# Five state buffers, an earlier z chunk and an earlier state weight in a hybrid decoder layer (8 cores)

## The chip, the cores and the metric

The kernel runs on the 8 cores of one Trainium2 chip. Every core does the same program on its own prompt sequence and its own 16 sample sequences; no core waits for another. The metric is the device time of the slowest core in microseconds (us). PE is TensorE, DVE VectorE, ACT ScalarE, POOL GpSimd and SP SyncE, which here only issues DMA transfers.

## The reference, cut to what matters

One layer of a conditioned decoder: a short-convolution head group and a Mamba-2 head group side by side, an output projection, a layer norm, and an MLP with a second layer norm. Each core has one prompt of 2048 tokens and 16 samples of one token. For the samples the Mamba-2 part is one step of the recurrence on a state of 16 heads x 64 x 128 floats (512 KB) each, which is read, changed and written back:

```python
proj = jnp.einsum('bld,dk->blk', u, w_in)
gb, gc, hv, z, xbc, dt_raw = jnp.split(proj, cuts, axis=-1)
xbc_c = jax.nn.silu(causal_dwconv(xbc, ssm_conv_buf, ssm_conv_w)[0] + ssm_conv_b)
dt = jax.nn.softplus(dt_raw + dt_bias); a = -jnp.exp(a_log)
acs = jnp.cumsum(dta, axis=-1)                       # within a chunk of 128 tokens
lmat = jnp.exp(where(causal, acs[s] - acs[t]))       # decay between two tokens
decay_out = jnp.exp(acs[..., -1:] - acs)             # weight of a token in the chunk's state
# samples: state = state * exp(dt * a) + (dt * x) outer B ;  y = state . C
y = group_rms_norm((y + xh * d_skip) * jax.nn.silu(z), ssm_norm_w, SSM_GROUPS)
```

## The kernel before, in words

Each engine has its program, in a fixed order, and semaphores tie them together. The stages follow one another: modulation vectors and input (to about 110 us), the xBC projection with its convolution (`UNITS`, to about 180 us), **the sample stage** (about 180 to 290 us), sixteen chunks of the prompt's scan and short convolution (to about 600 us), the output projection with a layer norm, and the MLP with a layer norm.

The change is in the sample stage. In it run side by side:

- PE computes the prompt's z in 16 chunks of 128 tokens (`z_chunk(i)`, 16 matmuls 128x512 each), and ACT applies silu and stores each as 512 KB in an HBM scratch (`silu_z(i)`, `zscr<-s_R`). A tile may be filled when the store before the last has landed.
- PE spreads B and C of sample j over all partitions (`rows_j(j)`), from a row that ACT prepared (`row_j(j)`).
- POOL decays the state of sample j (`Stb * dAch`, line 1470). From sample 5 on it waits for the addition of sample j-1.
- DVE runs `sample(j)`: the outer product (samples 0 to 3 by DVE, later ones by ACT's `outer(j)`), the addition to the decayed state (`v_st` reaches `st_add(j)`), the product with C (`st_mul(j)`), and the reduction.
- SP runs a loop over j: it waits for the addition of sample j, issues the write of the state (`nss<-s_R`, line 1594), then waits for the product of sample j-1 and the landing of its write, and issues the read of state j+3 into the buffer that came free (`s_R<-sts`, line 1598). The states have four buffers. Three reads are issued early (line 1584), the fourth when the table `selh`, which shares its place, is done with (line 1589, 174 us).
- Between them the decays of the scan are prepared. DVE makes `W1` (dt * a and its negative), ACT its companion `W2` (the logarithm of dt); POOL copies each twice (lines 1461 and 1464, `l_w` counts to 4); PE makes the cumulative sums of `W1`; ACT copies them (`acs`, `Ecol`, `dec`: `ac_act` 2 to 4); DVE forms the state weight `wst` from them (a subtraction, `ac_dve` 5, ACT's exponential, `ac_act` 5, a product, `ac_dve` 6). PE forms the row sums in two halves (`sum_rows`, 32 small float32 matmuls each) in the PSUM bank in which the cumulative sums lay. ACT and DVE split them in bf16 parts (`split_rows`, `rest_rows`: `a_aa`, `v_aa`). POOL then loads `SEL` and the first adaLN weights behind the decay of sample 5.

The next stage, the scan, takes over the places of the state buffers: `xTb`, `Lh`, `xdtw` with `CBm`, and `Mq` lie at the offsets 0, 1024, 2048 and 3072, the scaled conv tile `cB[0]` at 12804. So chunk 0 waits there for the last writes of the states (`d_nss`).

Of the kernel before, what the change touches and what calls it, by code (L numbers as in the profile page):

```python
# [9 lines left out]
ALU = mybir.AluOpType  # L10
# [3 lines left out]
NS = 16  # L14
# [23 lines left out]
def mm(pe, out, pairs):  # L38

    last = None  # L40
    for i, (l, m) in enumerate(pairs):
        last = pe.matmul(out, lhsT=l, rhs=m, start=(i == 0), stop=(i == len(pairs) - 1))  # L42
    return last
# [6 lines left out]
def build_program():  # L50
# [34 lines left out]
    with ExitStack() as es:  # L85
# [67 lines left out]
        d_xin = [sem(f"d_xin{i}") for i in range(4)]  # L153
        d_st = [sem(f"d_st{i}") for i in range(4)]
        d_nss = [sem(f"d_nss{i}") for i in range(4)]
        d_out = sem("d_out")
# [57 lines left out]

        Stb = [r2f(i * 1024, 1024).rearrange("p (k n) -> p k n", n=128) for i in range(4)]
        selh = r2f(3072, 1024)
# [89 lines left out]
        def pe_program(pe):  # L306
# [78 lines left out]
            mm(pe, pb[6][:, 0:256], [(mle, W1[:, :, 0, 0:16])]).then_inc(p_prep, 1)  # L385
            mm(pe, pb[6][:, 256:512], [(ones, W1[:, :, 0, 0:16])]).then_inc(p_prep, 1)
            pe.wait_ge(l_w, 4)
            pe.wait_ge(ac_act, 4)
            pe.wait_ge(ac_dve, 5)
            sum_rows(0)  # L390
            z_chunk(3)
            rows_j(2)
# [262 lines left out]
        def act_program(act):  # L655
# [139 lines left out]
            for c in range(17):  # L795
# [51 lines left out]
                if c < 16:  # L847
                    k = c // 2
                    if c == 0:
                        act.wait_ge(d_nss[0], 64)  # L850
                    else:
                        act.wait_ge(v_sadd, 2 * c)
                        act.wait_ge(p_po, 2 * c)
                        A(Sbf, Sst).then_inc(a_sbf, 1)
# [12 lines left out]
                    if c == 0:  # L867
                        act.wait_ge(d_nss[1], 64)
                    exps(0)
# [9 lines left out]
                    exps(2)  # L879
                    act.wait_ge(v_pf, 2 * c + 2)  # L880
                    if c >= 2:
                        act.wait_ge(v_ymc, c - 1)
# [103 lines left out]
        def dve_program(dve):  # L986
# [104 lines left out]
            def sample(j):  # L1091
                St = Stb[j % 4]
                bj = pb[4 + j % 2]
# [7 lines left out]
                if j < NOLD:  # L1101
                    if j == 0:
                        dve.wait_ge(sm_dve, 5)
                    dve.wait_ge(p_bcj, j + 1)
                    tt(T1v, Bv, xv, ALU.mult).then_inc(v_st, 1)
                    dve.wait_ge(v_st, 4 * j + 1)
                else:
                    dve.wait_ge(a_ou, j - NOLD + 1)
# [19 lines left out]
            sample(0)  # L1128
            dve.wait_ge(ac_act, 4)
            tt(wst, acs, pb[6][:, 256:512], ALU.subtract).then_inc(ac_dve, 1)  # L1130
            dve.wait_ge(ac_act, 5)
# [24 lines left out]
            for c in range(17):  # L1156
# [47 lines left out]
                if c < 16:  # L1204
                    dve.wait_ge(a_xt, c + 1)
                    if c == 0:
                        dve.wait_ge(ac_dve, 6)
                        dve.wait_ge(d_nss[2], 64)
                    if c >= 1:
# [205 lines left out]
        def pool_program(pool):  # L1415
# [44 lines left out]
            for i in (1, 2):  # L1460
                pool.tensor_copy(out=W1[:, :, i, :], in_=W1[:, :, 0, :]).then_inc(l_w, 1)
            pool.wait_ge(ac_act, 1)
            for i in (1, 2):
                pool.tensor_copy(out=W2[:, :, i, :], in_=W2[:, :, 0, :]).then_inc(l_w, 1)
            pool.wait_ge(sm_act, 5)
            for j in range(NS):
                if j > NOLD:
                    pool.wait_ge(v_st, st_add(j - 1))
                pool.wait_ge(d_st[j % 4], 16 * (j // 4 + 1))
                pool.tensor_tensor(out=Stb[j % 4], in0=Stb[j % 4], in1=bc(dAch[:, :, j].unsqueeze(2), [128, 8, 128]), op=ALU.mult).then_inc(l_sd, 1)  # L1470
                if j == 5:
# [6 lines left out]
            for c in range(17):  # L1478
# [14 lines left out]
                def weight_scores(q):  # L1493
# [3 lines left out]
                    if c == 0 and q == 0:  # L1497
                        pool.wait_ge(d_nss[3], 64)
                    if c >= 1:
# [70 lines left out]
        def sp_program(sp):  # L1570
# [11 lines left out]
            sp.dma_start(out=selh[0:16, :], in_=selh_d).then_inc(d_selh, 16)  # L1582
            for j in range(3):
                sp.dma_start(out=flat(Stb[j]), in_=sts_d[j]).then_inc(d_st[j], 16)
# [3 lines left out]
            sp.wait_ge(p_prep, P_DTX)  # L1588
            sp.dma_start(out=flat(Stb[3]), in_=sts_d[3]).then_inc(d_st[3], 16)
            sp.dma_start(out=nscp_d, in_=nscp_sb[:].rearrange("p a b -> p (a b)")).then_inc(d_out, 16)  # L1590
            sp.dma_start(out=nscs_d, in_=nscs_sb[:].rearrange("p a b c -> p (a b c)")).then_inc(d_out, 16)
            for j in range(NS):
                sp.wait_ge(v_st, st_add(j))
                sp.dma_start(out=nss_d[j], in_=flat(Stb[j % 4])).then_inc(d_nss[j % 4], 16)
                if 1 <= j and j + 3 < NS:
                    sp.wait_ge(v_st, st_mul(j - 1))
                    sp.wait_ge(d_nss[(j - 1) % 4], 16 * ((j - 1) // 4 + 1))
                    sp.dma_start(out=flat(Stb[(j + 3) % 4]), in_=sts_d[j + 3]).then_inc(d_st[(j + 3) % 4], 16)
            for c in range(16):
# [29 lines left out]
            sp.wait_ge(d_out, 176)  # L1629
            for i in range(4):  # L1630
                sp.wait_ge(d_nss[i], 64)

# [104 lines left out]
```

## Time and profile before

| | us |
|---|---|
| runs | 1249.6, 1243.72, 1249.24 (median 1249.24) |
| profiled execution | 1243.22 |
| its span, slowest core (2) | 1241.7 |
| spans of the eight cores | 1231.7 to 1241.7 |
| granted TensorE clock, mean, core 2 | 0.964 of full |
| busy, share of the span | PE 87%, DVE 61%, ACT 45%, POOL 27% |

All rows below are of core 2, the slowest. Times in them are us from the start of the span. A timeline row has the start, the time in us, engine, source line, operation, tiles and count; in brackets is the engine's idle time before it and what ended that. Many operations go through helpers, so one line number (L42, L656, L988) stands for many uses, and the shape, the tile and the time tell which it is.

### The profile page before, as it was taken

Reading aid. Unit: us, or ns where it says so; the run is one execution under the profiler, and the core shown is the slowest. Engines: PE = TensorE matmul, PEld = TensorE weight load, DVE = VectorE, ACT = ScalarE, POOL = GpSimd, SP = SyncE. Lnnn points to the kernel's source line nnn. Section 1 sums busy time; section 2 is a strip of 40 time slices with the busy share of each in tenths; the row PEclk is TensorE's granted clock in tenths of the full one; section 3 lists DMA queues with packets and bytes.
Section 4 is the critical chain, followed back from the end, with each engine's and each line's share of the span. In section 5 each row is a group of like instructions: output and inputs, shape, how many; then the busy total and the mean of one; then the engine's idle time right before and its main releaser. Section 6 shows DMA issues by size and latency. Waiting matters only on the chain.

```text
span 1241.7 us, 21182 instructions; the slowest of 8 cores (1231.7 to 1241.7 us)
## 1 busy us (share of the span) xinstructions
PE 1075.6 (87%) x6984; PEld 538.5 (43%) x7097; DVE 753.8 (61%) x1053; ACT 561.7 (45%) x944; POOL 329.3 (27%) x358
## 2 busy tenths in 40 slices
PE   0079987887999998989699999999999999999964
PEld 0035434333555554545344444444444444444443
DVE  1089976667888888888425557444344444434685
ACT  0077783664666666666326566201300330033565
POOL 1122113334556556545222230000000000001431
PEclk9999997987999999999799999999999999999986
DMA  9991033997556764422730040422222222221123
GB/s 233 235 189 26 1 87 105 260 300 162 90 92 102 111 112 78 77 55 50 244 134 1 1 85 1 69 36 50 35 35 35 35 44 42 34 35 20 51 85 136
DMA packets 32697, 110.91 MB, mean 89 GB/s; under 512 B 4112, under 2 KB 6800, under 8 KB 31104
## 3 DMA queue, kind: packets, MB, share of 16 engines
q0 software_dynamic: 17952, 48.18, 24.8%
q1 hardware_dynamic: 12336, 52.99, 13.3%
q10 hardware_dynamic: 2304, 8.39, 2.0%
q8 instruction: 60, 0.98, 0.3%
q14 instruction: 45, 0.37, 0.1%
HBM read 128.88 MB, written 28.83 MB: 127 GB/s over the span
## 4 chain that ended last, share of the span: by engine, by line
PE 55%; DVE 18%; DMA 10%; issue 9%; ACT 7%; POOL 1%; DVEq 0%; ACTq 0%; SPq 0%; POOLq 0%
PE PS L42 53%; DVE s_R L996 11%; ACT s_R L656 6%; DVE s_R L988 5%; DMA s_WR<-w_ada 5%; DMA nss<-s_R 3%; DMA s_R<-sts 1%; DMA s_U<-woutb 1%; PE PS L547 1%; DVE s_U L993 1%; DVE s_U L988 1%; PE PS L457 1%; POOL s_R L1470 0%; ACT s_small L656 0%; ACT s_U L656 0%
## 5 line engine op out<-in xcount | busy, mean ns | idle before, releaser
L42 PE MATMUL PS<-s_R,s_WR 128*128 128x512 bf16 (+2 forms) x2967 | 529.2, 334 | 6.8 <-DVE s_R L988 1.7
L42 PEld LDWEIGHTS PS<-s_R,s_WR 128*128 128x128 bf16 x3024 | 253.6, 98 | 279.0 <-issue 5.8
L42 PE MATMUL PS<-s_U,s_WR 128*128 128x512 bf16 (+1 forms) x1413 | 276.6, 342 | 24.6 <-ACT s_R L656 10.7
L656 ACT ACTIVATE s_U<-PS 128x512 f32<-128x512 f32 (+1 forms) x171 | 83.6, 509 | 307.7 <-PE PS L42 303.3
L996 DVE SCALAR_TENSOR_TENSOR s_R<-PS,s_mod,s_R 128x512 f32<-128x512 f32 (+1 forms) x168 | 121.3, 724 | 145.3 <-PE PS L42 144.3
L656 ACT ACTIVATE s_R<-PS 128x1024 f32<-128x1024 f32 (+4 forms) x207 | 151.5, 756 | 87.6 <-PE PS L423 33.9
L42 PEld LDWEIGHTS PS<-s_U,s_WR 128*128 128x128 bf16 x1440 | 118.6, 98 | 146.3 <-issue 33.1
L988 DVE TENSOR_TENSOR s_R<-PS,s_U 128x512 bf16<-128x512 f32 (+1 forms) x160 | 91.5, 586 | 126.5 <-ACT s_U L656 126.1
L996 DVE SCALAR_TENSOR_TENSOR s_R<-s_R,s_vecs 128x1024 f32<-128x1024 f32 (+1 forms) x96 | 129.2, 1346 | 41.4 <-ACT s_R L656 37.0
L1501 POOL TENSOR_TENSOR s_R<-s_R 128x512 bf16<-128x512 f32 x64 | 101.8, 1593 | 126.1 <-DVE s_R L1215 75.0
L988 DVE TENSOR_TENSOR s_R<-PS,s_R 128x512 f32<-128x512 f32 (+1 forms) x150 | 107.4, 758 | 22.3 <-PE PS L42 15.3
L42 PE MATMUL PS<-s_R,s_U 128*128 128x512 bf16 (+1 forms) x484 | 107.1, 374 | 3.9 <-DVE s_R L996 2.8
L656 ACT ACTIVATE s_R<-s_R 128x512 f32<-128x512 f32 (+5 forms) x91 | 76.0, 841 | 60.8 <-DVE s_R L988 60.0
L1555 POOL TENSOR_TENSOR s_U<-s_U,s_R 128x512 f32<-128x512 f32 (+1 forms) x53 | 61.5, 1159 | 94.3 <-DVE s_R L996 93.6
L656 ACT ACTIVATE s_R<-s_R,s_vecs 128x1024 bf16<-128x1024 f32 (+1 forms) x64 | 73.3, 1148 | 25.2 <-DVE s_R L996 13.5
L988 DVE TENSOR_TENSOR s_R<-s_R 128x1024 f32<-128x1024 f32 (+5 forms) x56 | 63.7, 1160 | 27.7 <-POOL s_R L1470 18.5
L656 ACT ACTIVATE s_U<-s_R 128x512 bf16<-128x512 f32 (+1 forms) x72 | 41.1, 578 | 79.6 <-DVE s_R L996 54.8
L42 PEld LDWEIGHTS PS<-s_R,s_U 128*128 128x128 bf16 x496 | 45.8, 101 | 66.2 <-issue 20.8
L303 POOL DMA_DIRECT2D s_WR<-w_down x16 | 8.5, 529 | 219.0 <-PE PS L42 204.8
L42 PE MATMUL PS<-s_cTb,s_WR 128*128 128x17 bf16 x384 | 12.3, 173 | 58.7 <-DMA s_WR<-w_ada 58.7
L656 ACT ACTIVATE s_R<-s_U,s_vecs 128x512 f32<-128x512 f32 (+1 forms) x72 | 54.2, 761 | 13.6 <-DVE s_U L988 12.7
L996 DVE SCALAR_TENSOR_TENSOR s_R<-s_R,s_small,s_vecs 128x512 bf16<-128x512 f32 x32 | 55.0, 1759 | 2.2 <-ACT s_small L656 2.2
(162 smaller groups left out, 882.1 us busy)
## 6 DMA issues: line engine op xcount, KB each, us to landing
s_R<-x SPq DMA_DIRECT2D x8, 2048.0 KB, 19.5
s_WR<-w_in POOLq DMA_DIRECT2D x36, 256.0 KB, 10.6
s_R<-sts SPq DMA_DIRECT2D x16, 512.0 KB, 7.8
zscr<-s_R ACTq DMA_DIRECT2D x16, 512.0 KB, 8.0
nss<-s_R SPq DMA_DIRECT2D x16, 512.0 KB, 8.6
s_WR<-w_ada POOLq DMA_DIRECT2D x32, 256.0 KB, 7.6
s_R<-zscr SPq DMA_DIRECT2D x16, 512.0 KB, 4.1
s_WR<-w_up POOLq DMA_DIRECT2D x16, 512.0 KB, 5.2
```

The source lines that it names most:

```text
L42: last = pe.matmul(out, lhsT=l, rhs=m, start=(i == 0), stop=(i == len(pairs) - 1))
L303: pool.dma_start(out=slot(slot_m(b)).rearrange("p k c -> p (k c)"), in_=(w_up_d if kind == "u" else w_down_d)[q * 4 + n]).then_inc(d_w[slo ...
L457: last = pe.transpose(out=pbb[0][:, kx * 128:(kx + 1) * 128], in_=ymix[:, 8 + kx, ch], identity=identb[:])
L547: pe.matmul(pb[6][:, 0:n], lhsT=ones, rhs=lsum[:, 0:n], start=True, stop=True).then_inc(L["p_mean"], 1)
L656: A = lambda out, in_, func=AF.Copy, **kw: act.activation(out=out, in_=in_, func=func, **kw)
L988: return dve.tensor_tensor(out=out, in0=in0, in1=in1, op=op)
L993: return dve.tensor_scalar(out=out, in0=in0, scalar1=s1, scalar2=s2, op0=op0, op1=op1)
L996: return dve.scalar_tensor_tensor(out=out, in0=in0, scalar=s, in1=in1, op0=op0, op1=op1)
L1501: pool.tensor_tensor(out=Mq[q], in0=Lh[q % 2].rearrange("p (h t) -> p h t", t=128), in1=bc(CBm[c % 2][:, q // 2, :].unsqueeze(1), [128, 4, ...
L1555: pool.tensor_tensor(out=lsum[:, 0:n], in0=X1(0, t0, n) if kk == 1 else lsum[:, 0:n], in1=X1(kk, t0, n), op=ALU.add).then_inc(L["l_sum"], 1)
```

## The change

The states get a fifth buffer, at offset 12804 (over tables that are done with once `wst` is), and the buffers are put in another order, so that state 0 takes the place at 3072 with the later load, and states 1 to 3 the early ones. State 4's read is issued ahead of SP's loop, once `wst` and `W2` are made; in the loop state j+4 is read. The waits of the next stage for the buffers' last writes are regrouped. PE does `z_chunk(3)` ahead of the first row sums. DVE does the subtraction for `wst` inside `sample(0)`, ahead of the state's addition. POOL decays state 0 before it copies `W2`.

```diff
-        Stb = [r2f(i * 1024, 1024).rearrange("p (k n) -> p k n", n=128) for i in range(4)]
+        Stb = [r2f(o, 1024).rearrange("p (k n) -> p k n", n=128) for o in (3072, 0, 1024, 2048, 12804)]
+        n_st = lambda b: len(range(b, NS, 5))
...
+            z_chunk(3)
             pe.wait_ge(l_w, 4)
             pe.wait_ge(ac_act, 4)
             pe.wait_ge(ac_dve, 5)
             sum_rows(0)
-            z_chunk(3)
             rows_j(2)
...
-                        act.wait_ge(d_nss[0], 64)
+                        act.wait_ge(d_nss[1], 16 * n_st(1))
...
-                        act.wait_ge(d_nss[1], 64)
+                        act.wait_ge(d_nss[2], 16 * n_st(2))
...
                     act.wait_ge(v_pf, 2 * c + 2)
+                    if c == 0:
+                        act.wait_ge(d_nss[4], 16 * n_st(4))
...
             def sample(j):
-                St = Stb[j % 4]
+                St = Stb[j % 5]
...
                     tt(T1v, Bv, xv, ALU.mult).then_inc(v_st, 1)
+                    if j == 0:
+                        dve.wait_ge(ac_act, 4)
+                        tt(wst, acs, pb[6][:, 256:512], ALU.subtract).then_inc(ac_dve, 1)
                     dve.wait_ge(v_st, 4 * j + 1)
...
             sample(0)
-            dve.wait_ge(ac_act, 4)
-            tt(wst, acs, pb[6][:, 256:512], ALU.subtract).then_inc(ac_dve, 1)
             dve.wait_ge(ac_act, 5)
             tt(wst, wst, dtall, ALU.mult).then_inc(ac_dve, 1)
...
-                        dve.wait_ge(d_nss[2], 64)
+                        dve.wait_ge(d_nss[3], 16 * n_st(3))
...
-            pool.wait_ge(ac_act, 1)
-            for i in (1, 2):
-                pool.tensor_copy(out=W2[:, :, i, :], in_=W2[:, :, 0, :]).then_inc(l_w, 1)
             pool.wait_ge(sm_act, 5)
             for j in range(NS):
+                if j == 1:
+                    pool.wait_ge(ac_act, 1)
+                    for i in (1, 2):
+                        pool.tensor_copy(out=W2[:, :, i, :], in_=W2[:, :, 0, :]).then_inc(l_w, 1)
                 if j > NOLD:
                     pool.wait_ge(v_st, st_add(j - 1))
-                pool.wait_ge(d_st[j % 4], 16 * (j // 4 + 1))
-                pool.tensor_tensor(out=Stb[j % 4], in0=Stb[j % 4], in1=bc(dAch[:, :, j].unsqueeze(2), [128, 8, 128]), op=ALU.mult).then_inc(l_sd, 1)
+                pool.wait_ge(d_st[j % 5], 16 * (j // 5 + 1))
+                pool.tensor_tensor(out=Stb[j % 5], in0=Stb[j % 5], in1=bc(dAch[:, :, j].unsqueeze(2), [128, 8, 128]), op=ALU.mult).then_inc(l_sd, 1)
...
-                        pool.wait_ge(d_nss[3], 64)
+                        pool.wait_ge(d_nss[0], 16 * n_st(0))
...
-            for j in range(3):
+            for j in range(1, 4):
                 sp.dma_start(out=flat(Stb[j]), in_=sts_d[j]).then_inc(d_st[j], 16)
...
             sp.wait_ge(p_prep, P_DTX)
-            sp.dma_start(out=flat(Stb[3]), in_=sts_d[3]).then_inc(d_st[3], 16)
+            sp.dma_start(out=flat(Stb[0]), in_=sts_d[0]).then_inc(d_st[0], 16)
...
+            sp.wait_ge(ac_dve, 6)
+            sp.wait_ge(ac_act, 1)
+            sp.dma_start(out=flat(Stb[4]), in_=sts_d[4]).then_inc(d_st[4], 16)
             for j in range(NS):
                 sp.wait_ge(v_st, st_add(j))
-                sp.dma_start(out=nss_d[j], in_=flat(Stb[j % 4])).then_inc(d_nss[j % 4], 16)
-                if 1 <= j and j + 3 < NS:
+                sp.dma_start(out=nss_d[j], in_=flat(Stb[j % 5])).then_inc(d_nss[j % 5], 16)
+                if 1 <= j and j + 4 < NS:
                     sp.wait_ge(v_st, st_mul(j - 1))
-                    sp.wait_ge(d_nss[(j - 1) % 4], 16 * ((j - 1) // 4 + 1))
-                    sp.dma_start(out=flat(Stb[(j + 3) % 4]), in_=sts_d[j + 3]).then_inc(d_st[(j + 3) % 4], 16)
+                    sp.wait_ge(d_nss[(j - 1) % 5], 16 * ((j - 1) // 5 + 1))
+                    sp.dma_start(out=flat(Stb[(j + 4) % 5]), in_=sts_d[j + 4]).then_inc(d_st[(j + 4) % 5], 16)
```

## Rows read from the trace of the kernel before

**Rows 1.** Windows: start:end, length, busy us of each engine, clock, DMA share, GB/s

```profile
188.00:208.00 20.00, 12.90 (x67) 10.13 (x69) 10.91 (x10) 6.16 (x7) 7.57 (x4) 0.68 0.14 57
208.00:228.00 20.00, 18.33 (x76) 8.02 (x77) 18.56 (x16) 14.23 (x28) 3.92 (x3) 0.92 0.90 268
228.00:284.00 56.00, 48.52 (x231) 19.58 (x234) 35.57 (x30) 35.35 (x98) 19.80 (x14) 0.90 1.01 280
```

**Rows 2.** The chain that ended last, pieces between 228 and 285 us

```profile
229.97 13.30 DMA nss<-s_R
...
243.34 11.20 DMA s_R<-sts
...
277.10 7.06 DMA s_R<-sts
```

**Rows 3.** Waits from 180 to 300 us: total, times, longest us

```profile
POOL s_R L1470 <- DMA s_R<-sts: 49.6, 8, 18.2
```

**Rows 4.** Timeline of PE

```profile
182.52 3.04 PE L42 MATMUL PS<-s_R,s_cst 16*128 16x512 f32 x8
195.05 0.71 PE L42 MATMUL PS<-s_cst,s_R 128*96 128x128 f32 x2 [9.49 <-DVE s_R L988]
...
201.38 3.62 PE L42 MATMUL PS<-s_R,s_U 128*128 128x512 bf16 x15
...
205.97 0.46 PE L42 MATMUL PS<-s_cst,s_R 128*96 128x128 f32 x2
...
209.55 3.62 PE L42 MATMUL PS<-s_R,s_U 128*128 128x512 bf16 x15
```

**Rows 5.** Timeline of POOL

```profile
183.37 1.16 POOL L1461 COPY s_R<-s_R 128x512 f32<-128x512 f32 x2 [8.31 <-DVE s_R L992]
185.94 1.16 POOL L1464 COPY s_WR<-s_WR 128x512 f32<-128x512 f32 x2 [1.40 <-ACT s_WR L656]
187.07 8.50 POOL L1470 TENSOR_TENSOR s_R<-s_R 128x1024 f32<-128x1024 f32 x4
```

**Rows 6.** Line 1470, the decays: ns min/median/max, first and last start

```profile
L1470 POOL TENSOR_TENSOR s_R<-s_R x16: 1900/1912/2885, 187.1 to 284.3; 128x1024 f32<-128x1024 f32 x16
```

**Rows 7.** Timeline of ACT

```profile
185.19 0.31 ACT L656 ACTIVATE s_R<-s_R 128x128 f32<-128x128 f32 x1
...
185.71 0.91 ACT L656 ACTIVATE s_R<-PS 128x256 f32<-128x256 f32 x3
...
201.64 1.02 ACT L656 ACTIVATE s_R<-PS 96x1024 bf16<-96x1024 f32 x1 [6.22 <-PE PS L42]
...
298.73 1.14 ACT L656 ACTIVATE s_R<-s_R,s_vecs 128x1024 f32<-128x1024 f32 x1
```

**Rows 8.** Timeline of DVE

```profile
189.07 2.85 DVE L988 TENSOR_TENSOR s_R<-s_R 128x1024 f32<-128x1024 f32 x1 [4.10 <-POOL s_R L1470]
...
194.50 0.41 DVE L988 TENSOR_TENSOR s_R<-s_R,PS 128x256 f32<-128x256 f32 x1
...
195.52 0.43 DVE L988 TENSOR_TENSOR s_R<-s_R 128x256 f32<-128x256 f32 x1 [0.61 <-ACT s_R L656]
...
224.56 1.23 DVE L988 TENSOR_TENSOR s_R<-s_R 128x1024 f32<-128x1024 f32 x1
...
228.68 1.23 DVE L988 TENSOR_TENSOR s_R<-s_R 128x1024 f32<-128x1024 f32 x1 [0.24 <-DVE s_R L1114]
...
288.96 1.22 DVE L1114 TENSOR_REDUCE s_R<-s_R 128x8 f32<-128x1024 f32 x1
```

**Rows 9.** SP's issues, and line 1589's time to landing

```profile
L1589 SPq DMA_DIRECT2D s_R<-sts x1: 327/327/327, 173.9 to 173.9; - x1
...
DMA to landing us min/median/max: 8.5/8.5/8.5
...
192.01 0.33 SPq L1594 DMA_DIRECT2D nss<-s_R  x1
```

**Rows 10.** Landing of all state reads (first row) and all state writes (second)

```profile
DMA to landing us min/median/max: 5.6/7.8/17.1
...
DMA to landing us min/median/max: 2.9/8.6/13.6
```

More of the change, by code:

```diff
@@ L153, in build_program @@
         d_xin = [sem(f"d_xin{i}") for i in range(4)]
-        d_st = [sem(f"d_st{i}") for i in range(4)]
-        d_nss = [sem(f"d_nss{i}") for i in range(4)]
+        d_st = [sem(f"d_st{i}") for i in range(5)]
+        d_nss = [sem(f"d_nss{i}") for i in range(5)]
         d_out = sem("d_out")
@@ L1629, in sp_program @@
             sp.wait_ge(d_out, 176)
-            for i in range(4):
-                sp.wait_ge(d_nss[i], 64)
+            for i in range(5):
+                sp.wait_ge(d_nss[i], 16 * n_st(i))
         with nc.Block() as block:
```

## The prediction

> **What bounds the kernel now.** I read the trace from the outside in. The windows of the stretch come first [rows 1]: the reader is to see that the sixteen DMA engines are nearly idle from 188 to 208 us (share 0.14), at 0.90 in the next 20 us, and full from 228 to 284 us (1.01, 280 GB/s). No compute engine is full in that last window: PE is busy 48.5 and DVE 35.6 of 56 us. The chain that ended last says the same: in that window it runs through writes of states, reads of states and, only between them, through the engines [rows 2]. The last read (sample 15's state) lands at 277.10 + 7.06 = 284.16 us. POOL's waits for the reads add up to 49.6 us [rows 3]. So from 228 us on the stage goes at the pace of its DMA traffic, and what matters is when that traffic begins, how much of it stands ahead of the last state, and how densely it runs.
>
> Why it begins late is on PE and DVE. The cumulative sums end at 182.52 + 3.04 = 185.56 us, and PE then stands for 9.49 us until the row sums start at 195.05 [rows 4]. What releases them is DVE's subtraction for `wst`, which ends at 194.50 + 0.41 = 194.91 us, because it is queued behind all of `sample(0)` [rows 8]. Its operand was ready at 185.71 + 0.91 = 186.62 us [rows 7]. After the pause PE runs the first row sums slowly: 16 pairs take 201.38 - 195.05 = 6.33 us, against 209.55 - 205.97 = 3.58 us for the second half, which ran at the full granted clock [rows 4]. The mean granted clock of 188 to 208 us was 0.68 [rows 1], that is, a good part of it at 1.2 and not 2.4 GHz, behind the idle stretch. ACT copies the rows out at 201.64 us [rows 7], DVE needs that copy before `sample(1)`, and only sample 1 lets SP ask for the fifth state: POOL's decay of sample 4 waits 18.2 us, the longest of its waits for a read [rows 3].
>
> **The change, step by step.** The times are of this one profiled execution.
>
> *POOL's order.* The copies of W1 end at 183.37 + 1.16 = 184.53 us [rows 5]. The exponential of the sample decays ends at 185.50 [rows 7]. State 0 now has the late load: its issue at 173.88 us plus 8.5 us is 182.4 us [rows 9], so it is there. Decay 0 starts at 185.55 and takes 1.90 to 1.91 us [rows 6]: it ends at 187.45, where before it ended at 187.07 + 1.9 = 188.98 [rows 5]. The two copies of W2 (1.16 us, [rows 5]) come behind it, and behind them queue decays 1 to 3 and, through `l_w`, the row sums on PE. DVE's state addition 0 will run beside those copies. Before, it ran beside decay 1 and took 2.85 us [rows 8], against 1.23 us for the same addition at 224.56 [rows 8]; the decay beside it took 2.89 us, the longest of its kind [rows 6]. I take the pair as run one after the other: both the copies and the addition are over by 187.45 + 1.16 + 1.23 = 189.85 us. Bounds: 188.6 (no slowing) and 190.3 (the addition takes 2.85 us again).
>
> *DVE's order.* The subtraction now ends at 186.62 + 0.06 + 0.41, about 187.1 us, before decay 0 is ready, so it is hidden by DVE's wait for POOL. Sample 0's multiplication and reduction follow the addition and end at 192.5; the product for `wst` (0.43 us, [rows 8]) ends near 193.0 instead of 195.95.
>
> *PE's order.* `z_chunk(3)` starts at 185.6 and takes 3.6 us (as in [rows 4]): it ends at 189.2, hidden under the wait for POOL's copies. The row sums start at about 189.9 instead of 195.05. PE has not been idle, so I price them at the full-clock 3.58 us [rows 4]: they end at 193.5 instead of 201.5. At the slow price of 6.33 us they would end at 196.2. ACT's copy thus starts at 193.6 instead of 201.64: **8.0 us** earlier, with 5.3 and 9.3 us as bounds. DVE's next stop (the remainder rows, then `sample(1)`) depends on this copy, and so do the row of sample 2 and the z tiles behind it; everything up to 228 us moves by this amount. The second row sums lose `z_chunk(3)` ahead of them, which is a microsecond or two to PE alone.
>
> *The fifth buffer.* State 4 is asked for when `wst` is done (193.0 us) instead of at iteration 1 of SP's loop. SP stands in that wait with the write of state 0 queued behind it, which before went out at 192.01 us [rows 9] and now goes out at about 193.4. That costs nothing: nothing needs this write before iteration 1, at about 198.5 us. Both transfers run in a stretch that was idle. Decay 4 may now fall beside DVE's addition 1, at a price of 0 to 2.85 - 1.23 = 1.6 us of DVE [rows 8], in a stretch that is not yet the bound. Afterwards each read is asked for one sample earlier, so one write (0.52 MB) fewer stands ahead of the last read. The added wait on ACT, for the write of state 14 ahead of chunk 0's conv scale, is covered: that activation ran at 298.73 us [rows 7], the last reduction began at 288.96 [rows 8], and a state write lands in 8.6 us (median, 13.6 at worst, [rows 10]), counted from about 5 us before that reduction. The other regrouped waits ask for earlier samples than before, or for sample 15 at the same place on POOL. They are priced at nothing.
>
> *The sum.* I count the DMA work up to the landing of state 15. Before, it was 0.14 x 20 + 0.90 x 20 + 56 = 76.8 us of full engines [rows 1]. After, I take off one write, 0.52 MB at 280 to 298 GB/s, 1.8 us, and 3.6 us for state 4's read and state 0's write, both done by 197.6. What remains, 71.4 us, starts at 197.6 us, when ACT's third z tile and the write of state 1 begin. With no gap the last state lands at 269.0; with the 0.10 of idle that the 20 us behind the start showed before [rows 1], at 271.0. I take 271, against 284.16: **13 us** earlier. With the shift alone it is 8. The other bound is where DVE has no stall at all: additions 4.12 us apart (224.56 to 228.68, [rows 8]), the first of them 8.0 us earlier, give addition 15 at 216.6 + 45.3 = 261.9 and its reduction 2.65 us later at 264.5, against 288.96: 24.5 us earlier.
>
> Behind the stage nothing holds to the old clock time: chunk 0 waits for the last sample on PE, ACT, DVE and POOL, the later loads are paced by consumption, and the store tail follows the last layer norm. I pass the 13 us on in full.
>
> The Trainium skill, HBM Reference, gives a core some 358 GB/s when both cores of an HBM domain stream. The trace shows 280 GB/s at full engine share in this stretch [rows 1], with GpSimd's casting loads in it. By the page's figure, as an estimate, the remaining 20.6 MB would be moved in 57.5 us and DMA would cease to be the bound. By my sum it stays the bound, and 71.4 us stands.
>
> **From the sum to the measured time.** The profiled execution took 1243.22 us, its span 1241.7. The median of the three runs is 1249.24, 6.0 us above it, with the lowest run at 1243.72. The forecast is 1230.2 us on the profiled execution's footing and 1236.2 on the median's. I give 1236.
>
> **The rivals.**
>
> *The stage becomes engine-bound.* The 1.01 share may stand for transfers that wait on each other and not for full bandwidth. The steady part speaks for it: with four buffers the turn of a buffer is its read, its compute and its write, and the reads and writes in the chain [rows 2] are long where several are in flight. A fifth buffer would then pull the pace towards DVE's 4.12 us, up to the 24.5 us above: 1218.7 to 1225 us, with 1231 as its upper edge. Against it: the share does not fall below 0.9 behind 208 us. The page above would have it so.
>
> *The fifth buffer brings nothing, only the earlier start stays.* Reads asked for earlier only lengthen every landing, and the writes on which SP waits come later by as much. Gain 5 to 9 us: 1240 to 1244 on the median's footing. For it: the chain already runs through writes as long as 13.30 us [rows 2].
>
> *The row sums don't move.* If PE's clock falls all the same and the copies of W2 are held up, ACT's copy starts at 199 to 201 us. Then only state 4's early read counts, at most 3 us: 1246 us, no measurable change.
>
> *State 0 lands late, and the kernel is slower.* State 0's is now the load issued at 173.88 us, and POOL stands on it with W2's copies, `l_w` 4 and the row sums behind. It has 11.7 us of room until 185.55. It landed in 8.5 us here; the longest read of a state took 17.1 us [rows 9, 10]. Each microsecond above 11.7 delays the row sums by one: at 18 us they stand where they stood before, and at some 30 us even the fifth buffer's part is gone and 6 us are lost on top, giving 1255 us. Nothing in the trace comes near it.
>
> **How the numbers follow.** Chances: the forecast (gain 10 to 16 us) 0.45, engine-bound (16 to 24.5) 0.19, start only (5 to 9) 0.21, no change 0.11, slower 0.04. The range takes in the forecast, the start-only case and the nearer part of the engine-bound one: 1228 to 1246 us. A measurement here tells about 0.5%, 6.2 us, from no change. Faster by more than that: the first two and most of the third, 0.81. Within it: 0.14. Slower: 0.05.
>
> **What would show it.** In the profile after: the row sums on PE starting near 190 us with pairs 0.22 us apart, no 9 us gap ahead of them; ACT's row copy near 193.6; decay 0 ahead of the W2 copies, and addition 0 drawn out beside them; a state read issued near 193 us; a DMA share above 0.5 from 194 to 208 and at 1.0 from about 210; the last state landing near 271 us and the last reduction near 276. A steady pace below 4.6 us a sample speaks for the engine-bound rival, a median state write above 11 us for the start-only one. The prediction is wrong if the 8 us at the row sums are not there, or if the stage's gain is lost behind chunk 0.

## The result, and the profile after

The changed kernel took 1236.83 us (median of 8 runs, 1234.07 to 1244.14) against 1249.42 us for the kernel before (8 runs, 1243.72 to 1258.79). The ratio is 0.9909, 95% interval [0.9885, 0.9934]: 11 us faster, between 8 and 14. Measured once more beside other versions it was 0.9925 [0.9911, 0.9938], 9.3 us. The forecast was 1236 us and a gain of 13 us. The first is met; the second lies near the upper end of the first interval and beyond the second (8 to 11 us). That 1236 was hit within 1 us is partly luck: the forecast stood on a median of 1249.24 for the kernel before, which took 1249.42 us in these measurements but 1245.7 beside the repetition, where the changed kernel took 1236.51.

The profiled execution took 1237.29 us; its slowest core is core 5 with 1235.7 us, where before it was core 2 with 1241.7. Between the two profiled executions the gain is thus 5.9 us. The two traces are therefore compared core by core as well. The stage is measured from the first copy of W1 on POOL to the memset behind sample 15 on DVE (in both kernels the same instructions), and "the rest" is what lies behind it until the end of the core's span:

| mean of the eight cores, us | before | after |
|---|---|---|
| start of the stage | 182.95 | 183.68 |
| row sums start (PE) | 194.63 | 190.41 |
| row copy starts (ACT) | 200.73 | 194.22 |
| end of the stage | 288.50 | 280.34 |
| length of the stage | 105.55 | 96.67 |
| the rest | 949.40 | 948.86 |
| POOL's waits for state reads | 47.9 | 9.4 |
| ACT's waits for z stores | 9.3 | 9.8 |

So the stage is 8.9 us shorter and starts 0.7 us later, and what is won in it is passed on in full. On core 2 alone the end moved from 290.53 to 278.41 us, 12.1 us, close to the forecast; on core 5 it moved from 289.73 to 284.20, 5.5 us. In the profiles of three versions below two cores ran at a lower clock than the others: behind the stage with the fifth buffer alone, and within it with the three orders and with the last combination, where these two cores are left out of the stage's mean.

The windows of core 2 after, the same core and columns as in [rows 1] (the last window ends 2.4 us before the stage does):

```profile
188.00:208.00 20.00, 16.51 (x94) 11.32 (x93) 17.71 (x15) 10.44 (x11) 9.58 (x5) 0.91 0.59 189
208.00:228.00 20.00, 18.79 (x68) 6.86 (x67) 16.35 (x14) 14.30 (x33) 6.52 (x7) 0.91 0.88 233
228.00:276.00 48.00, 42.79 (x218) 17.61 (x216) 33.50 (x29) 32.37 (x91) 17.31 (x10) 0.89 0.98 303
```

The first 20 us are filled: DMA share 0.59 instead of 0.14, granted clock 0.91 instead of 0.68, DVE busy 17.7 instead of 10.9 us. From 228 us DMA is full as before.

The start of the stage on PE, after, core 5, which answers to [rows 4]:

```profile
183.39 3.04 PE L42 MATMUL PS<-s_R,s_cst 16*128 16x512 f32 x8
186.27 3.62 PE L42 MATMUL PS<-s_R,s_U 128*128 128x512 bf16 x16
190.96 0.43 PE L42 MATMUL PS<-s_cst,s_R 128*96 128x128 f32 x2 [1.07 <-POOL s_WR L1471]
191.22 0.38 PE L42 MATMUL PS<-s_cst,s_WR 128*96 128x128 f32 x2
191.44 0.38 PE L42 MATMUL PS<-s_cst,s_R 128*96 128x128 f32 x2
```

The gap of 9.49 us is gone. `z_chunk(3)` stands in it, and then PE waits 1.07 us for POOL's W2 copies. The pairs of row sums follow each other at 0.22 us, the full-clock pace. The second half did not keep it. On core 5 it comes behind a wait of 1.98 us for ACT, and from its third pair on it ran at 0.43 us a pair:

```profile
196.64 1.09 PE L42 MATMUL PS<-s_R,s_cst 16*128 16x512 f32 x2 [1.98 <-ACT s_R L657]
...
197.95 0.50 PE L42 MATMUL PS<-s_cst,s_WR 128*96 128x128 f32 x2
198.24 0.64 PE L42 MATMUL PS<-s_cst,s_R 128*96 128x128 f32 x2
198.67 0.63 PE L42 MATMUL PS<-s_cst,s_WR 128*96 128x128 f32 x2
```

From the first to the last start it took 4.9 to 5.1 us on six of the eight cores, where it took 3.5 us on all eight before.

POOL and DVE at the same place, core 5, which answer to [rows 5] and [rows 8]:

```profile
186.58 1.91 POOL L1475 TENSOR_TENSOR s_R<-s_R 128x1024 f32<-128x1024 f32 x1 [1.18 <-ACT s_R L657]
...
187.59 0.42 DVE L991 TENSOR_TENSOR s_R<-s_R,PS 128x256 f32<-128x256 f32 x1 [1.74 <-ACT s_R L657]
...
188.44 2.16 POOL L1471 COPY s_WR<-s_WR 128x512 f32<-128x512 f32 x2
188.59 1.53 DVE L991 TENSOR_TENSOR s_R<-s_R 128x1024 f32<-128x1024 f32 x1 [0.58 <-POOL s_R L1475]
...
190.56 5.83 POOL L1475 TENSOR_TENSOR s_R<-s_R 128x1024 f32<-128x1024 f32 x3
...
192.69 1.94 DVE L991 TENSOR_TENSOR s_R<-s_R 128x256 f32<-128x256 f32 x1
...
199.91 1.91 POOL L1475 TENSOR_TENSOR s_R<-s_R 128x1024 f32<-128x1024 f32 x1 [3.52 <-DMA s_R<-sts]
```

The two copies took 2.16 us instead of 1.16 beside DVE's addition, which took 1.53 instead of 1.23, and DVE's product for `wst` took 1.94 instead of 0.43 us beside the decays. Both DVE operations read two SBUF tensors. The product put state 4's read at 194.75 us instead of the 193.0 forecast.

The chain that ended last, core 5 after, the pieces over 8 us in the stage, against [rows 2]:

```profile
224.54 13.14 DMA zscr<-s_R
...
238.86 11.83 DMA zscr<-s_R
...
251.87 8.00 DMA zscr<-s_R
...
261.06 10.25 DMA zscr<-s_R
```

Waits of core 5 after, from 180 to 300 us (total, times, longest), against [rows 3]:

```profile
DVE s_R L991 <- ACT s_R L657: 23.4, 12, 5.8
ACT s_R L657 <- DMA zscr<-s_R: 13.3, 6, 5.4
...
POOL s_R L1475 <- DMA s_R<-sts: 6.9, 2, 3.5
```

This is what the prediction had not seen. The states are much less late: POOL waits 6.9 us for reads on core 5, before 46.5 there (9.4 and 47.9 in the mean of the cores). In their place the stores of z set the pace on this core. ACT may not fill a z tile until the store before the last has landed, its outer product for the next sample is queued behind that, and DVE waits for the outer product. ACT's own waits for z stores are hardly longer than before (9.8 and 9.3 us, mean of the cores), but now DVE waits for ACT: 21.4 us, mean of the cores, before 9.9. It is not so on every core. Stores of z stand in the chain of six cores, with 14 to 43 us; on cores 4 and 6 it runs through writes of states (37 and 34 us), as before.

The prediction's landing can be read on its own core, core 2. First the decay of sample 15, then the windows from 188 us to the landing of its state, before and after:

```profile
271.79 1.91 POOL L1475 TENSOR_TENSOR s_R<-s_R 128x1024 f32<-128x1024 f32 x1 [2.55 <-DMA s_R<-sts]
...
188.00:284.20 96.20, 79.95 (x371) 37.77 (x379) 65.24 (x54) 55.94 (x133) 31.29 (x20) 0.85 0.81 232
...
188.00:271.70 83.70, 73.94 (x361) 34.15 (x360) 63.71 (x53) 54.07 (x127) 31.39 (x20) 0.92 0.87 258
```

The state landed at 271.7 us, where 271 was forecast. Over the eight cores the last landing moved from 282.0 to 272.2 us, 9.8 us.

### The profile page after: what moved, and what is told of

It reads as the page before. It is cut to its first block, busy times and chain, and to the rows that moved or that the text cites. A ratio compares the mean times of both kernels' runs of the same rounds, so it can differ in the third digit from the quotient of the medians.

```text
span 1235.7 us, 21297 instructions; the slowest of 8 cores (1223.8 to 1235.7 us)
## 1 busy us (share of the span) xinstructions
PE 1079.7 (87%) x7097; PEld 537.1 (43%) x7097; DVE 753.8 (61%) x1053; ACT 561.9 (45%) x944; POOL 329.3 (27%) x358
## 4 chain that ended last, share of the span: by engine, by line
PE 55%; DVE 17%; DMA 9%; issue 8%; ACT 8%; POOL 1%; DVEq 0%; ACTq 0%; POOLq 0%
PE PS L42 53%; DVE s_R L999 11%; ACT s_R L657 7%; DMA s_WR<-w_ada 5%; DVE s_R L991 4%; DMA zscr<-s_R 3%; DMA s_U<-woutb 1%; PE PS L548 1%; DVE s_U L996 1%; DVE s_U L991 1%; PE PS L458 1%; ACT s_U L657 0%; ACT s_small L657 0%; DVE s_R L1120 0%; POOL s_U L1560 0%
## 5 line engine op out<-in xcount | busy, mean ns | idle before, releaser
L42 PE MATMUL PS<-s_U,s_WR 128*128 128x512 bf16 (+1 forms) x1440 | 280.2, 341 | 22.1 <-ACT s_R L657 10.7
L657 ACT ACTIVATE s_U<-PS 128x512 f32<-128x512 f32 (+1 forms) x171 | 83.7, 509 | 307.7 <-PE PS L42 303.3
L657 ACT ACTIVATE s_R<-PS 128x1024 f32<-128x1024 f32 (+4 forms) x207 | 151.6, 756 | 88.8 <-PE PS L424 34.1
L991 DVE TENSOR_TENSOR s_R<-PS,s_U 128x512 bf16<-128x512 f32 (+1 forms) x160 | 91.5, 586 | 126.5 <-ACT s_U L657 126.1
L42 PE MATMUL PS<-s_R 128*128 128x64 bf16 (+1 forms) x320 | 44.0, 231 | 15.5 <-DVE s_R L991 14.7
```

The lines of the kernel that those rows point to most:

```text
L657: A = lambda out, in_, func=AF.Copy, **kw: act.activation(out=out, in_=in_, func=func, **kw)
L991: return dve.tensor_tensor(out=out, in0=in0, in1=in1, op=op)
```

## The experiments

Ratios are to the kernel before, measured on the same chip in the same rounds, with 95% intervals. The versions were measured in three sets, each on a chip of its own. The stage's length is the mean of the eight cores in one profiled execution. The two versions that were profiled twice differ by 0.5 and 2.1 us in it, so a difference of less than 2 us between two lengths shows nothing by itself.

| version | ratio | stage, us |
|---|---|---|
| before | 1 | 105.6 |
| changed kernel | 0.9909 [0.9885, 0.9934] | 96.7 |
| changed kernel again | 0.9925 [0.9911, 0.9938] | 97.2 |
| three orders, 4 buffers | 0.9957 [0.9936, 0.9978] | 98.0 (six cores) |
| subtraction alone, 4 buffers | 0.9984 [0.9966, 1.0001] | 98.5 |
| the same again | 0.9947 [0.9934, 0.9960] | 100.6 |
| fifth buffer alone | 0.9999 [0.9971, 1.0028] | 102.4 |
| subtraction and fifth buffer | 0.9935 [0.9921, 0.9948] | 97.3 |
| changed, W2 copies first | 0.9918 [0.9885, 0.9950] | 95.7 |
| changed, third z tile | 0.9915 [0.9901, 0.9929] | 97.2 |
| changed, z as bf16 | 0.9878 [0.9863, 0.9893] | 93.2 |
| before, z as bf16 | 0.9964 [0.9948, 0.9980] | 100.9 |
| changed, adaLN loads late | 0.9884 [0.9871, 0.9897] | 91.5 |
| W2 first, z as bf16, adaLN late | 0.9875 [0.9858, 0.9893] | 90.2 (six cores) |

**The parts of the change.** First the three orders without the fifth buffer: the POOL, PE and DVE hunks of the diff above, applied to the kernel before.

> The three orders alone (z chunk 3 ahead of the row sums, the subtraction inside sample 0, decay 0 ahead of the W2 copies), with the four buffers of before. Theory (the prediction's split): the row copy on ACT moves about 7 us earlier as in the changed kernel, the states' traffic begins that much earlier, and the kernel gains 7 to 8 us, about 60% of the whole; POOL goes on waiting some 30 us or more for state reads. Rival (the gain is the fifth buffer's): under 3 us. Rival (start only): the whole gain of the change, 11 to 12 us.

Measured: 0.9957, 5.3 us, less than the 7 to 8 expected and more than the 3 of the first rival. The stage is 7.6 us shorter, the row copy starts as early as in the changed kernel (10.5 us behind the start of the stage in both, 17.8 before), and POOL still waits 36 us for reads. The orders carry the larger part of the stage's gain.

Then the fifth buffer without the orders: `Stb`, SP's loop, the early read and the regrouped waits stay, the other hunks are undone.

> The fifth buffer alone (with its places, its early read and regrouped waits), all three orders as before. Theory: row sums stay near 195 us; state 4 is there early and one write fewer stands ahead of the last read, so the gain is 2 to 5 us. POOL's waits for state reads fall from some 50 us to under 20. Rival (start only): nothing, within 1 us. Rival (the fifth buffer makes the stage engine-bound): 10 us or more.

Measured: the stage 3.2 us shorter, the row sums at 194.1 us as before, POOL's waits for reads down to 11.8 us (mean). The timed ratio, 0.9999 [0.9971, 1.0028], shows no gain, as the start-only rival had it, though its interval reaches down to 3.6 us. So the fifth buffer's own worth is seen in the stage alone. The gains of the stage don't quite add up: 7.6 + 3.2 = 10.8 against 8.9 and 8.4 in the two profiles of the changed kernel.

Of the orders, only the subtraction inside sample 0:

```diff
                     tt(T1v, Bv, xv, ALU.mult).then_inc(v_st, 1)
+                    if j == 0:
+                        dve.wait_ge(ac_act, 4)
+                        tt(wst, acs, pb[6][:, 256:512], ALU.subtract).then_inc(ac_dve, 1)
```

> The subtraction for wst inside sample 0 alone, all else as before with four buffers. The row sums wait for it until 194.9 us before; the W2 copies are done at 187.1, so they can start near 187.3 us, right behind the cumulative sums and at the full granted clock: ACT's row copy near 191, 10 us earlier than before and 3 us earlier than in the changed kernel, z chunk 3 behind it. Theory (the start of the row sums sets the stage): a gain of 7 to 9 us, as good as the three orders together. Rival (z chunk 3 ahead is needed for the gain): under 4 us.

The start of the stage on PE in this version, core 1:

```profile
185.66 0.71 PE L42 MATMUL PS<-s_cst,s_R 128*96 128x128 f32 x2 [1.94 <-DVE s_R L988]
186.16 0.63 PE L42 MATMUL PS<-s_cst,s_WR 128*96 128x128 f32 x2
...
188.29 0.45 PE L42 MATMUL PS<-s_cst,s_R 128*96 128x128 f32 x2
188.58 0.38 PE L42 MATMUL PS<-s_cst,s_WR 128*96 128x128 f32 x2
...
190.54 3.62 PE L42 MATMUL PS<-s_R,s_U 128*128 128x512 bf16 x16
```

The row sums start at 185.66 us on this core, right behind the subtraction; in the mean of the cores they start 4.1 us behind the stage's start, in the changed kernel 6.7. But the first six of the sixteen pairs ran at the lower pace of 0.43 us here (the granted clock from 186 to 188 us was 0.50), and the row copy starts at 192.5 us (mean), 1.7 us ahead of the changed kernel, 0.7 us when counted from the stage's start, where 3 us had been expected. The stage was 98.5 us, the timed ratio only 0.9984, which did not agree with it. So it was measured again, unaltered:

> The subtraction alone with four buffers, unaltered, measured again: its stage was 98.5 us against 105.6 before, 7 us shorter, but its timed ratio 0.9984 [0.9966, 1.0001] said 2 us. If the stage is what the time follows, the ratio is near 0.9945; if the time is lost behind the stage, it is again above 0.997.

This time 0.9947, 6.6 us, with a stage of 100.6 us. Within what these measurements tell, the one subtraction does as much as the three orders together (0.9957 and 98.0 us). The 7 to 9 us expected of it were reached in neither timing.

The same with the fifth buffer, and the changed kernel with POOL's old order:

> Of the change only the subtraction inside sample 0 and the fifth buffer; W2 copies first and z chunk 3 behind the row sums, as before. Theory (only the start of the row sums and the traffic count; the two other orders are idle or harmful): row sums near 187, a stage of 95 to 96 us (105.6 before, 96.7 in the changed kernel), so as fast as the changed kernel or 1 us faster. Rival (z chunk 3 ahead fills PE's pause and is worth its 3.6 us): 2 to 4 us slower than the changed kernel.

> The changed kernel with POOL's old order (W2 copies ahead of decay 0). The row sums no longer wait for the copies but for z chunk 3, which ends about 1 us earlier than they started; decay 0 ends 1.2 us later. Theory: within 1.5 us of the changed kernel (ratio to before about 0.990), since one step gains what the other loses. Rival (decay 0 first carries part of the gain): 3 us or more slower than the changed kernel.

Subtraction and fifth buffer alone give 97.3 us of stage and 0.9935: what the whole change gives, within the intervals. With the W2 copies first the row sums start at 187.7 us instead of 190.4 and the stage is 95.7 us. In time it can't be told from the changed kernel, and its stage is not longer, so the rival that decay 0 first carries 3 us of the gain falls. The two smaller orders can be read at the row copy, counted from the stage's start (mean of the cores): 9.0 us with the W2 copies first, 9.7 with the subtraction and the fifth buffer alone, 10.5 in the changed kernel. So decay 0 first costs 1.6 us there, and `z_chunk(3)` ahead gains 0.7 once the W2 copies are first. Whether the stage's length follows (95.7, 97.3 and 96.7 us) isn't shown: these differences are within those of one version profiled twice.

**What bounds the stage behind its start.** The traffic is the same in all versions that don't leave bytes out: 24.6 to 24.8 MB between the stage's start and end, for which the DMA engines are busy 80 to 84 us (share times length), though the stage is 95.7 to 105.6 us long. In the kernel before that was 0.77 of 105.6 us, in the changed kernel 0.86 of 96.7.

A third z tile (in WR, in homes that are free then) adds a store in flight and no byte:

```diff
-                if i >= 2:
-                    act.wait_ge(d_zs[i % 2], 16 * (i // 2))
+                if i >= 3:
+                    act.wait_ge(d_zs[i % 3], 16 * (i // 3))
...
-                A(zst[i % 2], PS[:, (i % 2) * 1024:(i % 2 + 1) * 1024], AF.Silu).then_inc(a_z, 1)
+                A(zst[i % 3], PS[:, (i % 2) * 1024:(i % 2 + 1) * 1024], AF.Silu).then_inc(a_z, 1)
```

> The changed kernel with a third z tile ahead of the scratch store: the same bytes, one more store in flight, ACT waits for the store before the last but one. Theory (bound by bytes): ACT's waits for z stores (9.8 us, mean of the cores) vanish or nearly so, but the reads and writes of the states land later instead; the stage is 0 to 2 us shorter. Rival (the z tile's turn, store latency 8 us and more, is the new bound): 6 us or more shorter.

Its waits on core 0, from 183 to 285 us:

```profile
POOL s_R L1479 <- DVE s_R L994: 27.9, 4, 17.7
POOL s_R L1479 <- DMA s_R<-sts: 27.5, 7, 6.4
ACT s_R L658 <- PE PS L42: 14.5, 8, 6.4
DVE s_R L994 <- ACT s_R L658: 13.5, 7, 3.8
```

The waits for z stores are gone (0.8 us, mean of the cores, from 9.8) and those for state reads are back (26.0 from 9.4). The stage is 97.2 us, unchanged. Here one more buffer only chose which transfer is late.

Fewer bytes: silu(z) rounded to bf16 in the scratch (the only part of the computation that is altered, one rounding), read back into the place of `nscs_sb`, which is free once its store is out:

```diff
-    zscr_d = nc.dram_tensor("zscr", [16, 128, 1024], F32, kind="Internal").ap()
+    zscr_d = nc.dram_tensor("zscr", [16, 128, 1024], BF16, kind="Internal").ap()
...
-        zst = [r2f(8704 + i * 1024, 1024) for i in range(2)]
+        zst = [r2b(8704 + i * 1024, 1024) for i in range(2)]
+        zsb = nscs_sb[:].rearrange("p a b c -> p (a b c)")[:, 0:512].bitcast(BF16)
...
-                    tt(zs, tA, zs, ALU.mult).then_inc(v_g, 1)
+                    tt(zs, tA, zsb, ALU.mult).then_inc(v_g, 1)
```

> The changed kernel with silu(z) stored in the scratch as bf16 (rounded once; half the bytes of 16 stores and 16 loads, 4.2 MB fewer in the sample stage). Theory (from 208 us on the stage is bound by bytes): at 291 to 305 GB/s some 14 us less DMA work, the stage 8 to 14 us shorter than in the changed kernel, until DVE's 4.1 us a sample bounds it at about 83 us of length. Rival (latency and turns of buffers, not bytes): the waits for z stores halve, but the stage shortens by less than 5 us.

Measured: 0.9878, 15.2 us faster than the kernel before and some 6 us faster than the changed kernel in the same rounds. The DMA work in the stage fell from 83.4 to 71.6 us (20.6 MB), but the stage only by 4.0 us, from 97.2 to 93.2. The theory's 8 to 14 us, of a stage bound by bytes throughout, were missed. The rival's two numbers were met: ACT's waits for z stores fell from 9.8 to 5.4 us, and the stage shortened by less than 5. Its mechanism, that z's turn and not the traffic bounds the stage, does not fit the third z tile, which took those waits away and gained nothing. The windows of its slowest core, core 2:

```profile
208.00:228.00 20.00, 18.78 (x70) 7.21 (x70) 15.22 (x13) 13.85 (x33) 6.49 (x7) 0.91 0.73 191
228.00:268.00 40.00, 37.00 (x188) 14.64 (x187) 27.96 (x23) 28.17 (x75) 14.35 (x8) 0.96 0.99 276
```

DMA is at 0.73 where it was at 0.88 on this core, but from 228 to 268 us it stays at 0.99, while PE is busy for 37.0 of the 40 us. In the mean of the cores the chain of this version runs 38 us through PE and 14 through DMA, in the changed kernel 19 and 34. So in this version PE's pace bounds a good part of the stage and DMA the rest.

> The kernel before (four buffers, old orders) with silu(z) stored as bf16. Theory (bytes bound the second half of the stage, the row sums its start): the row sums stay at 195 us, and the stage shortens by 3 to 8 us. Rival (with four buffers the states' turn bounds it, not the bytes): under 2 us.

With four buffers and the old orders the same edit gives 4.7 us of stage and 0.9964, 4.5 us. POOL still waits 38 us for reads. The forecast of 3 to 8 us holds, and the row sums stay at 195.5 us: here too the bytes count in part.

The adaLN loads, out of the stage:

```diff
                     pool.dma_start(out=SEL[0:96, :], in_=sel_d).then_inc(d_sel, 16)
-                    for i in range(4):
-                        load_home(6 + i, w_ada2_d[i])
+            for i in range(4):
+                load_home(6 + i, w_ada2_d[i])
             pool.wait_ge(v_st, st_add(NS - 1))
```

> The changed kernel with POOL's four loads of the first adaLN weights (float32 read, bf16 written) issued behind decay 15 instead of behind decay 5, so that they land in chunk 0, where the DMA engines have room. In the 20 us behind their issue POOL's queue took 40% of the sixteen engines' time (8 us, SEL included). Theory (DMA work in the stage is the bound): 6 to 7 us less work, the stage 3 to 6 us shorter than the changed kernel's 96.9 us, ratio to before 0.988 to 0.990. Rival (the loads only fill gaps): within 1 us of the changed kernel.

Measured: 0.9884, 14.4 us, with a stage of 91.5 us, 5.7 us shorter than in the second profile of the changed kernel, which is of another set. Both are as expected. The DMA work fell from 83.4 to 76.5 us. Windows of its slowest core, core 7:

```profile
208.00:228.00 20.00, 18.78 (x67) 7.01 (x67) 16.24 (x14) 13.53 (x29) 4.34 (x3) 0.91 0.88 236
228.00:268.00 40.00, 40.00 (x215) 16.64 (x213) 30.74 (x26) 32.94 (x94) 15.38 (x9) 0.96 1.00 332
```

With the casting loads gone the same sixteen engines at full share carry 332 GB/s, and PE is busy for all of the 40 us on this core (36.4 to 40.0 on the eight). In the changed kernel the window was (core 5):

```profile
228.00:268.00 40.00, 33.93 (x126) 12.68 (x126) 25.31 (x21) 23.35 (x61) 13.38 (x7) 0.96 1.02 287
```

The mean of the eight cores in this window is 292 GB/s in the changed kernel and 323 with the late loads. What the casting loads cost is also seen in the changed kernel itself, where the DMA queues of core 2 from 183 to 284 us were (packets, MB, share of the sixteen engines; q1 is SP's queue, q10 ACT's, q0 POOL's with `SEL` and the weights):

```profile
q1 hardware_dynamic: 4189, 15.22, 46.6%
q10 hardware_dynamic: 2215, 8.03, 22.4%
q0 software_dynamic: 688, 1.44, 11.4%
```

Of 101 us that is 3.1, 2.8 and 8.0 us of the sixteen engines per MB.

At last three edits together: the W2 copies first, z as bf16, and the late adaLN loads.

> The changed kernel with the W2 copies first again, silu(z) stored as bf16, and the adaLN loads behind decay 15. DMA work in the stage falls by some 20 us, so DMA is no longer the bound. What is left is PE's pace of 4.61 us for a z chunk with its row (eleven chunks from z chunk 5 on) or DVE's 4.12. Theory: a stage of 87 to 90 us, ratio to before 0.983 to 0.986. Rival (something else bounds already): no shorter than the bf16 version's 93.2 us.

Six cores have a stage of 88.8 to 91.9 us, mean 90.2, at the upper edge of what was expected. The ratio is 0.9875, a smaller gain than the 0.983 to 0.986 expected. On core 0:

```profile
228.55 3.63 PE L42 MATMUL PS<-s_R,s_U 128*128 128x512 bf16 x16
233.16 3.63 PE L42 MATMUL PS<-s_R,s_U 128*128 128x512 bf16 x16
237.77 3.63 PE L42 MATMUL PS<-s_R,s_U 128*128 128x512 bf16 x16
242.38 3.63 PE L42 MATMUL PS<-s_R,s_U 128*128 128x512 bf16 x16
```

and over the stretch

```profile
228.00:256.00 28.00, 28.00 (x110) 10.65 (x108) 22.35 (x19) 22.78 (x61) 11.47 (x6) 1.00 0.96 302
```

The z chunks follow each other at 4.61 us without a gap, and PE is busy for 27.9 to 28.0 of these 28 us on all six cores: here the stage has become PE's. With this order of PE's work that puts the floor near 90 us, and it is the likely reason why the edits don't add up (93.2, 91.5 and 90.2 us). In chunk 0 POOL then waits 7.9 us for the last state write on core 0. It waits so in both versions with the late adaLN loads (9.3 and 8.6 us, mean of the cores) and in no other version here, so the loads, which stand in the queues beside that write, are the likely reason. The time behind the stage isn't longer for it: 949.6 us with the late loads alone, 949.3 in the second profile of the changed kernel. In time this version, the late adaLN loads alone and z as bf16 alone can't be told apart; all three are ahead of the changed kernel's 0.9925. The late loads are the cheapest: two lines moved, nothing rounded.

## Why the prediction was right, and where it missed

- **The start of the row sums.** Right in mechanism. The 9.49 us gap was DVE's queue order, and the subtraction alone removes it. The size: the row copy moved 6.5 us earlier on average, or 7.2 us counted from the start of the stage; forecast 8.0, bounds 5.3 and 9.3. The first half ran at the full-clock pace, as priced. The second half did not on six cores (4.9 to 5.1 us instead of 3.5), and that had no term.
- **POOL's order.** It was priced as neutral, hidden behind the addition. The row sums did wait for the copies (1.07 us), and with the copies first the row copy comes 1.6 us earlier. The term is small but not nothing: at the row copy this edit costs rather than gives. That it costs the stage anything isn't shown.
- **DVE beside POOL.** The addition with the copies was over at 190.6 us on core 5; forecast 189.85, upper bound 190.3, on a stage that started 0.9 us later there. That the product for `wst` would be stretched from 0.43 to 1.94 us was not priced. With it state 4's read went out at 194.75 us on core 5 instead of 193.0. POOL waited 3.52 us for that read on core 5 (2.6 to 3.6 us on the eight cores): it landed near 200 us there and not by 197.6. That cost the chain nothing: DVE began sample 1 at 198.40 us and did not wait for this decay. The Trainium skill says in GPSIMD Engine Reference (Specifications) that GpSimd shares its SBUF interfaces with VectorE and that the two contend when a DVE instruction has two SBUF inputs. The trace agrees: both stretched operations are of that kind, while the subtraction, which reads one operand from PSUM, took 0.42 us beside decay 0.
- **The fifth buffer's early read and SP's queue.** Right: the late write of state 0 held up no compute engine, and POOL's waits for reads fell to 9.4 us (47.9 before).
- **The DMA sum.** Up to the landing of state 15 it held, on the core it was made for. Core 2's last state landed at 271.7 us (271 forecast). From 188 us to the landing the work was 77.9 us of full engines before (0.81 of 96.2; 76.8 in the sum) and 72.8 after (0.87 of 83.7; 75.0 in the sum, with the 3.6 us that it took off for the early transfers). The bytes ahead of the landing fell from 22.3 to 21.5 MB in the mean of the cores, more than the one write (0.52 MB) taken off. In the stage as a whole the work stayed: 83.1 us after, 81.6 before.
- **From the landing to the gain: this is what was mis-sized.** The sum took what the last landing gains for what the stage gains, and core 2 for all cores. Over the eight cores the last landing moved by 9.8 us and the end of the stage by 8.2. On core 5 the last read was issued at 266.60 us and landed at 273.2, 9.0 us earlier than before, but decay 15 did not start until 277.29: it waited 3.05 us for DVE, which waited for ACT, which waited for z stores, and the stage ended only 5.5 us earlier.
- **One core for eight.** Core 2 gained 12.1 us. The forecast was worked out on it alone, the latest core of the stage before, whose last state landed 2.2 us later than the mean. The other cores ended up to 5.6 us earlier than it before, and gained less or came to be the latest themselves. In the profiled execution the slowest core took 1237.29 us, where the forecast on that footing was 1230.2.
- **The start-only rival** (5 to 9 us) came near in size (9.3 and 11 us in time, 8.9 in the stage), for another reason than it gave: landings hardly lengthened (the median state write took 8.2 us in the mean of the cores, 7.9 before), and the last landing did move beyond the start's shift.
- **The engine-bound rival.** Its price of 24.5 us was wrong. It took DVE's 4.12 us for the fastest pace, but PE's z chunk with its row takes 4.61. With DMA out of the way the stage shortens by 15 us (105.6 to 90.2), no more.
- **The rest of the kernel** took the gain in full: 949.4 and 948.9 us.
- **The rate at full share.** At full share the stage ran at 280 GB/s before and 303 after on core 2. From 228 to 268 us the mean of the cores was 292 GB/s in the changed kernel and 323 without the casting loads. The Trainium skill, HBM Reference (Specifications (TRN2)), gives about 358 GB/s a core when both cores of a domain stream. The trace came to 332 GB/s at most (core 7), so about half of the distance of this window to that figure went with the casting loads.

What stays open: the intervals of the first measurement (11 us) and the second (9 us) overlap, and the stage explains 8 to 9, while the two profiled executions first compared differ by 5.9. Whether the rest is scatter, or comes of which core is the slowest in each run, was not tried.

## What to carry to other kernels

When a stage is bound by its DMA work, count that work (share times length) to the end of the *last* transfer that anything waits for, of all streams and not only of the one that is late now, because a new buffer hands the wait to the next stream. Then price the floor by the slowest engine's pace per iteration and not by the one whose waits are being removed. Make the sum for all the cores and not for the latest alone: here the latest had 12.1 us to gain and the mean 8.2. And before adding buffers, look for transfers that need not be in the full stretch: here moving four casting loads shortened the stage by another 5 to 6 us, where the whole change had given 8.4 to 8.9.

## What the runs showed of the hardware

- A casting load (float32 read, bf16 written, on GpSimd's queue) costs more engine time than its bytes suggest. In the changed kernel POOL's queue took 8.0 us of the sixteen engines per MB, SP's 3.1 and ACT's 2.8 (core 2). Moving the four adaLN loads removed 1.3 MB and 6.9 us of engine time from the stage, 5.3 us per MB. The bf16 scratch removed 4.1 MB and 11.8 us, 2.9 us per MB.
- With total bytes fixed, the DMA engines' busy time in the stage stayed within 80 to 84 us over ten profiles of eight kernels, while the waits moved freely from one stream to the other.
- PE's first row sums behind a pause of only 1.9 us ran at 0.43 us a pair for the first six pairs and at 0.22 us from the eighth on (subtraction alone, core 1). What PE had done before the pause were the cumulative sums, small float32 matmuls of 16 rows. The granted clock was 1.00 from 182 to 184 us, 0.50 from 186 to 188, that is 1.2 and not 2.4 GHz, and 1.00 again from 190 to 194. In the three profiles without `z_chunk(3)` ahead they took, up to the row copy, 5.1 to 6.8 us on 22 of 24 cores, behind pauses of 1.9 to 2.3 us, and 3.8 on the other two, behind 1.9. Behind `z_chunk(3)`, with pauses of 0 to 1.7 us, they took 3.8 us on all eight cores of the changed kernel and of the version with the W2 copies first.
- A VectorE operation with two SBUF inputs is drawn out beside a GpSimd one: 0.43 to 1.94 us for the product of 128x256 floats, 1.23 to 1.53 and 2.85 us for additions of 128x1024; POOL's two copies went from 1.16 to 2.16 us beside such an addition.
